# Holding the first weight loads of a two-layer encoder step until four engines have entered their arm

**Profiler page.** One profiled execution on the slowest core, in us unless ns is written; L12 is line 12 of the kernel. 1 busy time (PEld: TensorE's weight loads), 2 busy tenths in 40 slices (PEclk: granted clock), 3 DMA queues, 4 the chain that ended last, 5 costly groups with the idle time before them and its releaser, 6 DMA issues.

```text
span 2121.5 us, 47520 instructions; the slowest of 8 cores (2100.4 to 2121.5 us)
## 1 busy us (share of the span) xinstructions
PE 2031.8 (96%) x16290; PEld 1335.5 (63%) x16290; DVE 627.6 (30%) x1318; ACT 830.3 (39%) x2231; POOL 499.1 (24%) x694
## 2 busy tenths in 40 slices
PE   4899999999999999999998999999999999999997
PEld 3665756667657777777764478886444444445564
DVE  4741111111111354444554531104332222111114
ACT  3536666576566544435353235554000000001111
POOL 1024434434444111110100001115322333310000
PEclk9999999999999999999999999999999999999999
DMA  9843444335534446552797545454554556427554
GB/s 235 224 84 58 85 73 86 64 60 88 84 58 84 89 92 99 94 101 58 132 197 161 159 120 86 81 81 88 98 107 73 95 94 109 73 38 161 125 116 156
DMA packets 103794, 220.92 MB, mean 104 GB/s; under 512 B 16398, under 2 KB 39814, under 8 KB 98310
## 3 DMA queue, kind: packets, MB, share of 16 engines
q0 software_dynamic: 63936, 142.63, 40.8%
q1 hardware_dynamic: 36870, 73.05, 11.0%
q10 hardware_dynamic: 2752, 2.09, 0.3%
HBM read 327.77 MB, written 32.57 MB: 170 GB/s over the span
## 4 chain that ended last, share of the span: by engine, by line
PE 90%; issue 3%; ACT 3%; DVE 2%; SPq 1%; ACTq 1%; DMA 0%; POOL 0%; DVEq 0%; POOLq 0%
PE bank L1973 19%; PE bank L844 16%; PE bank L831 13%; PE bank L1906 9%; PE bank L2218 9%; PE bank L1665 4%; PE bank L1127 2%; PE bank L1252 2%; PE bank L1395 2%; PE bank L1322 2%; PE bank L1208 1%; PE bank L857 1%; PE bank L1212 1%; PE bank L1224 1%; PE bank L1066 1%
## 5 line engine op out<-in xcount | busy, mean ns | idle before, releaser
L1973 PE MATMUL bank<-arena 128*128 128x480 bf16 x2048 | 421.9, 367 | 0.0
L844 PE MATMUL bank<-arena 128*128 128x256 bf16 (+1 forms) x3392 | 402.2, 276 | 8.3 <-DVE arena L693 3.9
L844 PEld LDWEIGHTS bank<-arena 128*128 128x128 bf16 x3392 | 330.0, 99 | 68.8 <-issue 15.7
L1973 PEld LDWEIGHTS bank<-arena 128*128 128x128 bf16 x2048 | 198.1, 98 | 209.9 <-issue 1.7
L831 PE MATMUL bank<-arena 128*128 128x480 bf16 (+2 forms) x1664 | 303.0, 336 | 0.2
L831 PEld LDWEIGHTS bank<-arena 128*128 128x128 bf16 x1664 | 152.3, 98 | 126.4 <-issue 6.6
L509 POOL DMA_DIRECT2D arena<-w_in x192 | 104.2, 558 | 468.2 <-PE bank L1903 208.2
L1906 PE MATMUL bank<-arena 128*128 128x256 bf16 x1792 | 198.2, 273 | 0.0
L2218 PE MATMUL bank<-arena 128*128 128x448 bf16 (+2 forms) x1120 | 194.8, 337 | 0.0
L1906 PEld LDWEIGHTS bank<-arena 128*128 128x128 bf16 x1792 | 174.3, 98 | 21.8 <-issue 0.4
L1366 ACT ACTIVATE arena<-arena 128x512 bf16<-128x512 f32 (+1 forms) x224 | 131.9, 636 | 142.0 <-DVE arena L1344 141.5
(11 more groups left out here) (200 smaller groups left out, 2206.3 us busy)
## 6 DMA issues: line engine op xcount, KB each, us to landing
arena<-w_in POOLq DMA_DIRECT2D x320, 256.0 KB, 7.2
arena<-xall SPq DMA_DIRECT2D x23, 1024.0 KB, 9.1
arena<-w_out POOLq DMA_DIRECT2D x12, 896.0 KB, 12.9
arena<-csk POOLq DMA_DIRECT2D x16, 512.0 KB, 5.9
arena<-csv POOLq DMA_DIRECT2D x16, 512.0 KB, 6.6
arena<-cfk POOLq DMA_DIRECT2D x16, 512.0 KB, 8.1
arena<-cfv POOLq DMA_DIRECT2D x16, 512.0 KB, 7.2
arena<-w_out POOLq DMA_DIRECT2D x8, 1024.0 KB, 13.4
```

Of the source, the lines that this page charges most:

```text
L844: ins = pe.matmul(out=bk[0:rows, 0:264 if n == 1 else 256], lhsT=hT[:, c, t0:t0 + rows], rhs=w[:, c, :], start=(c == 0), stop=(c == 15))
L1973: ins = pe.matmul(out=o, lhsT=slab[:, k, wc], rhs=h1T[:, k, t0:t1], start=(k == 0), stop=(k == 15))
```

**Old kernel.**

| what | value |
|---|---|
| measured, three runs | median 2133.22 us (2130.86 to 2333.31) |
| the profiled execution | 2123.09 us; span of its slowest core (5) 2121.5 us |
| spans of the odd cores 1, 3, 5, 7 | 2118.7, 2119.9, 2121.5, 2113.0 us |
| spans of the even cores 0, 2, 4, 6 | 2106.2, 2100.4, 2104.0, 2112.8 us |
| TensorE busy, core 5 | 2031.8 us, 96% of the span |
| granted TensorE clock, core 5 | 0.990 of full on average |
| ScalarE's read of the core's number and branch, core 5 | from 3.8 us to 10.7 us |
| TensorE's branch instruction, core 5 | starts at 5.3 us, takes 9.64 us |

**Computes.**

```python
# layer 0: RMSNorm, one projection, two attention mixers, gated, output projection, residual
def rmsnorm(x, g):
    x32 = x.astype(jnp.float32)
    y = x32 * lax.rsqrt(jnp.mean(x32 * x32, axis=-1, keepdims=True) + RMS_EPS)
    return (y * g.astype(jnp.float32)).astype(x.dtype)

def ab_project(h, w_in0, b_forget):
    p = jnp.einsum('bsd,dn->bsn', h, w_in0)          # d = 2048, n = 8200
    ...
    f_logit = p[..., o:o + FOX_HEADS].astype(jnp.float32) + b_forget.astype(jnp.float32)
    logf = jax.nn.log_sigmoid(f_logit)
...
# layer 0 for the prompt rows hp (4 x 2048 x 2048); the same for the sample rows hs with their caches
fq, fk, fv, fz, logf_p, sq, sk, sv, sz = ab_project(rmsnorm(hp, norm0_g), w_in0, b_forget)
fo = fox_prompt(fq, fk, fv, logf_p)                  # forgetting attention, causal
so = sb_prompt(sq, sk, sv)                           # stick-breaking attention, causal
mix = jnp.concatenate([fo * jax.nn.silu(fz), so * jax.nn.silu(sz)], axis=-1)
hp = hp + jnp.einsum('bsn,nd->bsd', mix, w_out0)
# layer 1: RMSNorm, projection to u, v, z, LayerNorm of v, mixing within 128 positions, output projection
# at the end a last RMSNorm
```

**Modification.** The four small loads (identity, norm weights, forget columns, forget bias) move from ScalarE's queue to GpSimd's, ahead of slab 1; the bias shares the semaphore of the forget columns. GpSimd then waits for four increments of a new semaphore before it issues slab 1. The four other engines each make one as the first thing in their arm, by a drain. ScalarE then runs a one-element square on a scratch tile that GpSimd has cleared.

```diff
     def load_first_slabs(pool):
 
-        pool.wait_ge(s_wfl, 16)
+        pool.wait_ge(s_wfl, 32)
...
-    def act_first(act):
-        act.dma_start(out=cst_words[:, 0:64], in_=cst[:, 0:64]).then_inc(s_cst, 16)
-        act.dma_start(out=gT, in_=gT_in).then_inc(s_gT, 16)
-        act.dma_start(out=wf32.rearrange("p c n -> p (c n)"), in_=w_forget).then_inc(s_wfl, 16)
-        act.dma_start(out=bfB, in_=bfg.partition_broadcast(128)).then_inc(s_bf, 16)
-
...
     def pool_first(pool):
+        pool.memset(scratch, 0.0).then_inc(s_zero, 1)
+        pool.dma_start(out=cst_words[:, 0:64], in_=cst[:, 0:64]).then_inc(s_cst, 16)
+        pool.dma_start(out=gT, in_=gT_in).then_inc(s_gT, 16)
+        pool.dma_start(out=wf32.rearrange("p c n -> p (c n)"), in_=w_forget).then_inc(s_wfl, 16)
+        pool.dma_start(out=bfB, in_=bfg.partition_broadcast(128)).then_inc(s_wfl, 16)
+        pool.wait_ge(s_arm, 4)
         for q in range(4):
             slab_quarter(pool, 1, w_in0[1], q)
+
+    def enter(eng):
+        eng.drain().then_inc(s_arm, 1)
...
-                    dve.wait_ge(s_bf, 16)
+                    dve.wait_ge(s_wfl, 32)
...
     def pe_program(pe):
+        enter(pe)
...
     def act_program(act):
+        enter(act)
+        act.wait_ge(s_zero, 1)
+        act.activation(out=scratch[:, 1:2], in_=scratch[:, 0:1], func=AF.Square)
...
     def dve_program(dve):
+        enter(dve)
...
     def sp_program(sp):
+        enter(sp)
...
-    return (pe_program, act_program, dve_program, pool_program, sp_program), (None, act_first, None, pool_first, sp_first)
+    return (pe_program, act_program, dve_program, pool_program, sp_program), (None, None, None, pool_first, sp_first)
```

More of the change, by code:

```diff
@@ L529, in role_program @@
     s_pt = sem("proj_tile_made")
-    s_wfl = sem("forget_columns_landed")
+    s_wfl = sem("forget_columns_and_bias_landed")
     s_wf = sem("forget_columns_made")
@@ L565, in role_program @@
     s_cst = sem("identity_landed")
-    s_bf = sem("forget_bias_landed")
     s_cst2 = sem("const_landed")
     s_cstf = sem("const_f32_made")
+    s_zero = sem("scratch_zeroed")
+    s_arm = sem("arm_entered")
     s_gT = sem("norm_weights_landed")
```

**After the run.** About level: a run takes 0.46% more time than it did.

The kernel became slower: 2145.67 us median, beside 2132.93 us for the kernel before, ratio 1.0046 (95% interval 1.0032 to 1.0061). That is 0.0046 x 2132.93 = 9.8 us. The ratio is taken from the fast runs alone; the medians also hold runs in which the cores of one die were granted a lower clock (2250.44 and 2325.58 us after, 2333.31 us before), so they lie further apart, 12.7 us. The forecast was 2130 us.

The account below looks back on a forecast made before the run. DMA was taken to limit the start and TensorE (96% busy) the rest; core 5's first value and key tiles ending at 34 instead of 37.07 us gave 2133.2 - 3 = 2130 us, range 2123 to 2136 us.

Parts of the forecast that it names:

- the transposes would come early: Start of core 5: first transposes near 14 us instead of 25.65 us, once contention and four issues leave ScalarE.
- the contention: Start of core 5: ScalarE's small loads, core-number read and arm jump ran while weights moved; first square only at 18.58 us.
- the start is carried to the end: After the start TensorE, 96% busy, holds the kernel; a start some us earlier ends earlier by about as much.
- The even cores: Even cores may lose some us at the start, but they are shorter by 1 to 20 us.
- the input tiles in the sum of DMA work: Start, behind the gate: three more input tiles, 9.1 us at 3.0 us each, beside two slabs' 16.7 us.
- that the weights would come first: Start of core 5: slabs and three tiles landed at 33 to 35 us, first value and key tiles ended at 34 us.
- the loads as one stream: Start: two slabs and three input tiles summed as 26 us from the gate's opening at 7 to 9 us.
- The rival: Start: arms entered near 12 us, GpSimd's jump meets the weights, key weights at 39 us, time 2136 us; no separate chance.
- the expected gain: Whole kernel: 3 us, from core 5's first value and key tiles ending at 34 us instead of 37.07 us.

**Why the prediction was wrong.**

The kernel became 9.8 us slower (ratio 1.0046, of 2132.93 us), where 3 us faster was forecast.

**Main cause.** Holding the first value weights until four engines had entered their arm delayed them from 1.59 to 10.56 us, into the time in which input tiles were now also requested early. On the slowest core the last value quarter landed at 36.6 us, not by 18.7 us, and the last key quarter at 48.0 us; TensorE stood waiting for them. The hold alone, put into the old kernel, gave a ratio of 1.0043 (1.0028 to 1.0058); the whole change without it gave 1.0003 (0.9993 to 1.0013). With the fourth and fifth input tile loaded only behind the weights, the hold kept in place, the ratio was 1.0017 (1.0007 to 1.0028): by these medians some six tenths of the loss is input traffic ahead of the weights and the rest fits the later start, a division that the intervals leave rough.

**Right in time, its cause only in part: the transposes would come early.** It was said that the first transposes of core 5 would move from 25.65 to about 14 us, because ScalarE's four small loads, its read of the core's number and its jump came while the weights moved. They moved to 16.79 us, 8.86 us earlier. But the contention was the smaller part. With the hold alone, where no weight moved until 12.85 us, they came 3.71 us earlier; with the small loads moved and the dummy square added, and the weights issued from 3.86 us, 7.52 us. Which of those two did it was not tried apart.

**Right: the start is carried to the end.** TensorE is busy for 96% of the span. An odd core that was 7.6 us late at its first score matmul was 8.2 us late in the last stage. The even cores, given as 1 to 20 us shorter, had been 8.7 to 21.1 us shorter than core 5, and none became the slowest.

**Wrong: the input tiles in the sum of DMA work.** The forecast added two slabs of weights (16.7 us of all DMA engines) and three input tiles (9.1 us), let the hold open at 7 to 9 us, and had all of it landed at 33 to 35 us. The weights took what was forecast, 16.2 us. The input tiles took 19.5 us: six of them moved before the weights had landed (864 packets, 144 a tile). The first weight load was issued at 10.56 us, and 10.56 + 16.2 + 19.5 = 46.3 us, beside 48.0 us measured. The sum held three tiles because the old kernel had loaded that many by then; but whatever makes the first tiles ready earlier also calls for the next ones earlier. A tile was also priced low: 21.2 us had been divided by seven tiles, where 889 packets are 6.2 tiles and the price is 3.4 us, not 3.0.

**Wrong: that the weights would come first.** A sum of work says when everything has landed, not which part lands first. By 21.5 us six input tiles had been requested, and from 20 to 30 us they took 81.2% of the engines' time and the weights 25.0%, where it had been 35.1% and 68.7%. The weights were the part that TensorE stood waiting for.

**Of little weight: the loads as one stream.** The sum ran both slabs without a gap, though each key quarter is issued only when its value quarter has landed, the last one at 37.12 us. But the three key quarters issued by 25.5 us were waited for too, until 43.73, 45.42 and 46.87 us; the last followed 1.23 us later.

**The rival was named, and its size was too small.** The other side was given as arms entered near 12 us and GpSimd's own jump meeting the weights, with key weights at 39 us and 2136 us. The sign was right. The arms were entered at 10.0 us, before that, and the key weights still landed at 48.0 us. GpSimd's jump was not the main reason: with GpSimd in its arm before the weights, the key weights were issued 4.7 us earlier and the ratio stayed 1.0047 (1.0032 to 1.0062).

**Where the expected gain went.** Even without the hold there was none (ratio 1.0003), though the first transposes came 7.5 us early. The third input tile landed at 30.4 us, at about the time of the old kernel (32.0 us at most), so the second pair of projection tiles started only 1.59 us earlier. Then TensorE, which had done little from 30 to 35 us (0.88 us busy), was granted a clock of 0.50 from 35 to 40 us, where the old kernel had 1.00: the pair took 5.79 us instead of 3.71 us and ended at 42.66 us beside 42.17 us. The DMA engines were busy all this time in both kernels (a share of 1.01 and 1.02 from 30 to 35 us). That their bytes, and not the engines' entry, set the second pair's start is the reading that fits; no run tested it.

What stays open: in the first measurement the slowest core lost more of its span in layer 1 (a granted clock of 0.979 against 0.990) than the start explains. Core 1 of the same execution did not, nor did the profiled core 5 in any of the later runs, and the profile before came from an execution 9.8 us under its kernel's median, so it is not put down to the change.

**What to carry to other kernels.**

When a load is held back to give another way, ask what will be requested meanwhile: here the input tiles of the next steps passed the weights that the first step needed. Look at the row of the transfer that ends last before the first matmul, not at the start of the first instruction. In a sum of DMA work, count the loads that the new times will call for, not those that the old times did, and order the bytes by who waits for them. And when an engine gets its first data early but must then wait again, look at the clock it is granted afterwards.

**What the runs showed of the hardware.**

The way in which the queues share the DMA engines changed with what was in flight. From 10 to 20 us of core 5 one input tile's bytes moved (1.01 to 1.06 MB in all six kernels), and the weights held 53% to 76% of the engines' time; from 20 to 30 us of the changed kernel, with up to four tiles outstanding, they held 25.0%. With the fourth and fifth tile held back they held 64.5% in that stretch.

The wait cost TensorE its clock too. Granted clock of core 5 in the changed kernel (stretch, length, TensorE's busy time, clock, DMA share, GB/s):

```profile
25.00:30.00 5.00, 1.75 (x8) 1.00 1.06 309
30.00:35.00 5.00, 0.00 (x0) 0.55 1.00 257
...
45.00:50.00 5.00, 3.92 (x23) 0.50 0.11 21
50.00:55.00 5.00, 5.00 (x52) 0.90 0.55 136
```

TensorE had done nothing since 26.75 us. The clock stood at 0.50, the 1.2 GHz level, from 35 us on, and four matmuls of 256 columns then took 1.01 us instead of the 0.60 us that they took at 32.01 us in the kernel without the hold. The granted clock was 0.90 from 50 to 55 us, once the matmuls ran without gaps. The record does not show every such stretch: with GpSimd in its arm first, the same four matmuls took 1.01 us at 45.36 us, and the granted clock reads 1.00 there. The DMA share fell to 0.11 from 45 to 50 us: SyncE issued no input tile between 30.39 and 50.91 us, so the tiles fetched early left the engines with nothing to do later.
